# Token transfers issued from ScalarE's queue in place of SP's, in a decoder trunk on eight cores

**Profiler page.** One profiled execution on the slowest core, in us unless ns is written; L12 is line 12 of the kernel. 1 busy time (PEld: TensorE's weight loads), 2 busy tenths in 40 slices (PEclk: granted clock), 3 DMA queues, 4 the chain that ended last, 5 costly groups with the idle time before them and its releaser, 6 DMA issues.

```text
span 883.9 us, 12682 instructions; the slowest of 8 cores (875.3 to 883.9 us)
## 1 busy us (share of the span) xinstructions
PE 795.7 (90%) x5256; PEld 480.4 (54%) x5256; DVE 375.7 (43%) x721; ACT 258.4 (29%) x385; POOL 151.4 (17%) x280
## 2 busy tenths in 40 slices
PE   3589999899799998869999999998989999997975
PEld 2147664584465565346676665664557675664321
DVE  1932421353646728247454432441257514563201
ACT  3422210012221212036254444342235314452010
POOL 3264510208695500020000010000000000100000
PEclk9799999999889999989999999999999999999898
DMA  9999999999999999999999999999899999999996
GB/s 273 320 337 334 334 332 331 334 330 326 337 312 330 343 332 333 334 336 332 336 332 329 332 333 336 337 332 334 271 324 310 341 338 339 330 326 334 288 320 240
DMA packets 41432, 287.42 MB, mean 325 GB/s; under 512 B 4984, under 2 KB 5304, under 8 KB 7456
## 3 DMA queue, kind: packets, MB, share of 16 engines
q1 hardware_dynamic: 38592, 277.40, 94.3%
q0 software_dynamic: 2496, 8.96, 3.0%
q10 hardware_dynamic: 288, 0.26, 0.1%
HBM read 283.62 MB, written 2.98 MB: 324 GB/s over the span
## 4 chain that ended last, share of the span: by engine, by line
PE 61%; DMA 32%; ACT 3%; issue 2%; DVE 1%; SPq 0%; DVEq 0%; ACTq 0%
PE ps L1579 59%; DMA raw<-in_w 27%; DMA raw<-in_w_core 3%; ACT w_hi L816 2%; DMA out_gla_p<-g_v 1%; PE ps L1798 1%; PE ps L1902 1%; PE ps L1705 0%; ACT L1035 0%; DVE raw_lo L1115 0%; ACT a_wb L816 0%; PE ps L1905 0%; ACT L816 0%; SPq L634 0%; DVE g_kE L1109 0%
## 5 line engine op out<-in xcount | busy, mean ns | idle before, releaser
L1579 PE MATMUL ps<-raw,h_own 128*36 128x512 f32 (+1 forms) x1152 | 259.8, 589 | 11.6 <-DMA raw<-in_w 5.6
L1579 PE MATMUL ps<-h_hi,w_hi 128*128 128x260 f32 x704 | 184.4, 299 | 14.1 <-ACT w_hi L816 14.1
L1115 DVE TENSOR_TENSOR raw_lo<-raw,w_hi 128x1024 fp32r<-128x1024 f32 x88 | 108.1, 1269 | 206.7 <-ACT w_hi L816 206.6
L1579 PE MATMUL ps<-h_lo,w_hi 128*128 128x260 f32 x704 | 179.2, 292 | 0.0
L1579 PEld LDWEIGHTS ps<-h_hi,w_hi 128*128 128x128 f32 x704 | 139.6, 198 | 40.8 <-issue 40.6
L1579 PEld LDWEIGHTS ps<-raw,h_own 128*36 128x36 f32 x1152 | 62.8, 113 | 156.1 <-issue 132.9
L1579 PEld LDWEIGHTS ps<-h_lo,w_hi 128*128 128x128 f32 x704 | 139.6, 198 | 0.2
L816 ACT ACTIVATE w_hi<-raw 128x1024 fp32r<-128x1024 f32 x88 | 88.1, 1050 | 136.5 <-DMA raw<-in_w 134.9
L1579 PE MATMUL ps<-h_hi,raw_lo 128*128 128x260 f32 x704 | 91.3, 282 | 0.0
L1579 PEld LDWEIGHTS ps<-h_hi,raw_lo 128*128 128x128 f32 x704 | 87.4, 188 | 0.0
L1579 PE MATMUL ps<-raw,shelf 128*64 128x512 f32 x256 | 61.8, 622 | 1.5 <-issue 1.5
(11 more groups left out here) (344 smaller groups left out, 820.5 us busy)
## 6 DMA issues: line engine op xcount, KB each, us to landing
raw<-in_w SPq DMA_DIRECT2D x220, 1024.0 KB, 15.7
raw<-in_w_core SPq DMA_DIRECT2D x42, 1024.0 KB, 20.4
late<-in_x SPq DMA_DIRECT2D x4, 520.0 KB, 8.8
mem<-in_mem POOLq DMA_DIRECT2D x2, 1024.0 KB, 18.3
a_lam<-in_d_w POOLq DMA_DIRECT2D x1, 1024.0 KB, 11.5
gates<-in_a_c POOLq DMA_DIRECT2D x1, 512.0 KB, 10.3
gates<-in_a_b POOLq DMA_DIRECT2D x1, 512.0 KB, 9.9
late<-in_gla POOLq DMA_DIRECT2D x1, 512.0 KB, 9.7
```

What stands on the lines that cost most here:

```text
L1115: return dve.tensor_tensor(out, a, b, ALU.subtract)
L1579: return pe.matmul(out, a, b, start=start, stop=stop)
```

**Old kernel.**

| | before |
|---|---|
| time, median of 2 runs | 886.79 us (886.61 to 886.96) |
| the profiled execution: its time, its span on the slowest core | 885.96 us, 883.9 us |
| spans of the 8 cores | 875.3 to 883.9 us |
| busy: TensorE, VectorE, ScalarE, GpSimd | 90%, 43%, 29%, 17% |
| moved by DMA over the span | 287.42 MB, mean 325 GB/s |
| chain that ended last | PE 61%, DMA 32%, ACT 3% |
| granted TensorE clock, this core | 0.965 |

**Task.**

```python
for l in range(DEPTH):                                   # DEPTH = 1
    h = rmsnorm(x, norm_pre[l])                          # x: (n, t, 2048)
    p = split_cols(h @ w_in[l])
    oa, a_re, a_im = s5_branch(p["a_x"], ...)
    ob, hs = hgrn2_branch(p["b_q"], p["b_f"], p["b_i"], ...)
    oc, gs = gla_branch(p["c_q"], p["c_k"], p["c_v"], p["c_r"], ...)
    od, lh, cb = rglru_branch(p["d_x"], ...)
    oe = mem_attend(p["e_q"], mem_k[l], mem_v[l])        # 256 memory tokens
    branches = jnp.stack([oa * silu(p["a_g"]), ob * silu(p["b_g"]), oc * silu(p["c_g"]),
                          od * silu(p["d_g"]), oe * silu(p["e_g"])], axis=2)
    pb = jnp.einsum("ntcw,cwd->ntcd", branches, w_branch[l])
    gate = jax.nn.sigmoid(h @ w_merge[l]).reshape(n, t, N_BRANCH, D_MODEL)
    merged = jnp.einsum("ntcd,ntcd->ntd", gate, pb)
    x = x + rmsnorm(merged @ w_out[l], norm_post[l])
```

**Change tried.** ScalarE's queue issues the four transfers of the tokens, at the head of its program. SP's queue begins with the weight units. Destinations, sizes, semaphores and all waits are the same.

```diff
         @block.sync
         def _(sp):
-            for q in range(4):
-                ks = slice(4 * q, 4 * q + 4)
-                sp.dma_start(h[:, ks], t["x"][:, ks]).then_inc(S(f"x_landed{q}"), 16)
             for u, (kind, name, part, parts) in enumerate(STREAM):
                 if u >= SLOTS:
                     sp.wait_ge(units_done, u - SLOTS + 1)
...
             def begin():
+                for q in range(4):
+                    ks = slice(4 * q, 4 * q + 4)
+                    act.dma_start(h[:, ks], t["x"][:, ks]).then_inc(S(f"x_landed{q}"), 16)
                 act.wait_ge(S("constants"), 2)
                 for q in range(4):
                     ks = slice(4 * q, 4 * q + 4)
```

**Estimate beforehand.** The prediction took the stream from HBM, 335 GB/s over 16 DMA engines, to bound the kernel. It summed -0.3 us for the start and +0.3 us for a few late slots to no change: 886.8 us, range 883.5 to 891.

**Effect.** New time over old: 1.0104, so slower.

| | before | after |
|---|---|---|
| time, median | 885.74 us (11 runs) | 896.85 us (12 runs) |
| ratio, 95% interval | | 1.0104 (1.0079 to 1.0129) |
| the profiled execution: its time, its span | 885.96, 883.9 us | 895.14, 893.0 us |
| moved by DMA, mean rate | 287.42 MB, 325 GB/s | 287.42 MB, 322 GB/s |

The change makes the kernel 1.04% slower, 9.2 us of 885.74 (0.0104 x 885.74). The median of after holds three runs that were disturbed on one die; the ratio leaves them out.

What follows compares the result with a forecast made beforehand.

Steps and rivals of the forecast that it cites:

- 1.81 us of issues leave SP's queue and buy nearly nothing: Start of SP's queue: the four token issues, 1.81 us from 0.74 us on, leave it; no byte is taken away.
- the 0.3 us that two queues filling at once were to save: First 4 us, DMA engines half idle at 150 GB/s: two queues filling at once may save some 0.3 us.
- In thirds of some 320 GB/s the tokens need about 20 us, so they are there at 20 to 22 us: Tokens sharing engines with weights and memory transfers: last quarter of 2.1 MB used at 20 to 22 us, before at 17.59.
- TensorE starts 3 to 4 us late, and that is absorbed: TensorE's first unit at about 29 to 30 us in place of 26.18; queued weights keep the engines from starving.
- the stock of weights on their way, put at over six units of 1 MB: SP's queue at 96.53 us: 19.69 us from issue to landing at 335 GB/s means over six units queued ahead.
- At worst the late start of 4 us is not made up, and the kernel takes 891 us: Strongest way to the other side: TensorE, busy 28.68 of 30 us from 80 to 110 us, keeps all 4 us late.

**Why the prediction was wrong.**

The prediction was 886.8 us, no change, with a range of 883.5 to 891. Measured was a ratio of 1.0104, that is 9.2 us more. The main cause: the tokens are needed first, and on a queue of their own they landed at 33.6 us in place of 17.6. The first matrix product came 16.7 us late, the eight weight slots filled up, and the DMA engines, which bound this kernel, had too little to do: a busy share of 0.78 and 0.81 between 42 and 80 us in place of 0.98 and 1.00, 3.3 MB or 9.9 us less moved in that time. With the same four transfers on ScalarE's queue and the weights held back until they had landed, the loss was gone (ratio 1.0005, 0.9987 to 1.0023).

- *1.81 us of issues leave SP's queue and buy nearly nothing.* Right. The first 4 us moved 148 GB/s in place of 150, so the 0.3 us that two queues filling at once were to save, a guess without a row behind it, do not show either. The kernel is paced by bytes, and the same 287.42 MB are moved.
- *In thirds of some 320 GB/s the tokens need about 20 us, so they are there at 20 to 22 us.* This is the step that failed. The queues do not share in thirds of the bytes; they take turns by packet. Between 12 and 26 us GpSimd's queue with the memory tiles, SP's with the weights and ScalarE's with the tokens moved 245, 244 and 245 packets, but the tokens' packets are 4,160 bytes and the others' 8,192, so the tokens had 0.89 of 4.42 MB, a fifth and not a third. The last quarter landed at 33.6 us. With the same tokens on the same queue as one transfer with rows of 16,640 bytes they landed 15.9 us after issue and the loss was gone (ratio 0.9998, 0.9980 to 1.0015).
- *TensorE starts 3 to 4 us late, and that is absorbed.* The mechanism was right, and so was its size at 3 to 4 us: in the kernel with the tokens in one transfer the first product came 5.2 us late and the time did not move. But the lateness was 16.7 us, and the stock of weights on their way, put at over six units of 1 MB from the 19.69 us that one takes from issue to landing, was mis-sized. That time is the last engine's: the parts of that unit, the 28th, landed from 108.1 to 116.2 us, and by then the bytes of 29.8 units had been moved. Counted in bytes, the stock before the issue at 75.86 us was 20 units issued less 18.0 moved, 2.0 units or 6.1 us. Three kernels whose first product came 10.5, 16.7 and 20.2 us late cost 4.2, 9.2 and 14.4 us, about one for one beyond 6 to 7 us. In the change, by the 21st unit, TensorE had made up 3.5 us of its delay, where it had waited for weights before, and the stock had given 3.7.
- *At worst the late start of 4 us is not made up, and the kernel takes 891 us.* The right direction, but only lateness beyond 6 to 7 us is not made up, and 4 us would have been; the lateness was too small by the same error as in the second point.
- That ScalarE issues the tokens costs nothing by itself, as the two kernels without a loss show, and lateness costs the same without it. With everything on SP's queue, but the tokens behind five or two weight units, the kernel is 1.65% (1.0136 to 1.0195) and 0.48% (1.0031 to 1.0065) slower.

The Trainium skill, "DMA: Bandwidth & Descriptors", in "Queues, rings and completion order", states that each DMA engine goes round-robin between the queue rows that have work, a whole packet from one before it switches. The counts of 245, 244 and 245 agree in that the turns were equal; how many rows make one turn they do not show. The same page of the Trainium skill, in "Issuing engines are not separate DMA queues", says that issuing from several engines only saves the sequencer's time; the 1.81 us saved here were worth nothing, and the order that one queue had kept was worth 9.2 us.

**What to carry to other kernels.**

In one queue the order of the issues is a priority; on two queues it is gone, and each gets bytes in the ratio of its packet sizes. So data that everything waits for belongs ahead of the bulk in the same queue, or else, on a queue of its own, in rows at least as long as those of the bulk. Before calling a late start absorbed, count units issued less the bytes moved at each issue just behind it, and add what the compute engines wait for weights up to there; the time from issue to landing is too kind, and not all of the stock can be used, as the engines do not run dry together.

**What the runs showed of the hardware.**

- Three queues with work at once moved the same number of packets, 245, 244 and 245 in 14 us, with rows of 8,192, 8,192 and 4,160 bytes. With rows of 16,640 bytes the counts were still 48 to 46, and the bytes 0.80 to 0.38 MB.
- The DMA engines do not run level: when the 28th unit of the kernel before landed, SP's queue had moved the bytes of 29.8 units, and its semaphore had risen in 16 steps from 108.1 to 116.2 us.
- Once work came back after a dry stretch, the engines were busy but slower: 284 GB/s at a share of 0.99 from 70 to 80 us of the kernel after, 335 GB/s at 1.01 before.
- A row of 16,640 contiguous bytes went as one packet: the tokens took 576 packets in four transfers and 144 in one, 128 rows and 16 small ones each time (864 and 432 in that queue, less the 288 that it has without them).
